# Group norms computed block by block inside the FFN phase of an encoder step

**Profiler page.** One profiled execution on the slowest core, in us unless ns is written; L12 is line 12 of the kernel. 1 busy time (PEld: TensorE's weight loads), 2 busy tenths in 40 slices (PEclk: granted clock), 3 DMA queues, 4 the chain that ended last, 5 costly groups with the idle time before them and its releaser, 6 DMA issues.

```text
span 2529.9 us, 32602 instructions
## 1 busy us (share of the span) xinstructions
PE 2347.8 (93%) x12571; PEld 2132.0 (84%) x12571; DVE 984.5 (39%) x2006; ACT 983.7 (39%) x1610; POOL 1170.1 (46%) x563
## 2 busy tenths in 40 slices
PE   6999916889956999999999999999999999999998
PEld 6999914445536999999999999999989999999998
DVE  3787874248463423233242243231243222242222
ACT  4555412247632433334342344332333333343432
POOL 3544484005204455555545544444444445555554
PEclk9999958899967999999999999999999999999999
DMA  5554400200234443436434345333344334344443
GB/s 142 141 138 125 93 6 5 1 16 2 27 137 140 131 133 116 130 107 183 140 109 117 108 141 153 109 101 108 104 147 144 101 99 117 106 134 132 127 128 104
DMA packets 533471, 272.14 MB, mean 108 GB/s; under 512 B 95116, under 2 KB 527045, under 8 KB 533317
## 3 DMA queue, kind: packets, MB, share of 16 engines
q1 hardware_dynamic: 533317, 270.06, 37.7%
HBM read 252.65 MB, written 17.43 MB: 107 GB/s over the span
## 4 chain that ended last, share of the span: by engine, by line
PE 68%; DVE 1%; DMA 0%; SPq 0%; issue 0%; ACT 0%; DVEq 0%; ACTq 0%
PE ffn_bank L138 22%; PE ffn_bank L139 22%; PE ffn_bank L140 22%; PE ffn_bank L2287 1%; PE ffn_bank L2191 1%; DMA ffn_w_raw<-in_w_out 0%; DVE ffn_xm_lo L2024 0%; PE ffn_bank L2212 0%; SPq L1799 0%; DVE ffn_xf_lo L2088 0%; DVE ffn_xT L2036 0%; DVE ffn_bank L2057 0%; DVE ffn_yrow L2107 0%; DVE ffn_bank L2079 0%; ACT ffn_xm_hi L1913 0%
## 5 line engine op out<-in xcount | busy, mean ns | idle before, releaser
L1892 POOL TENSOR_TENSOR ffn_w_lo<-ffn_w_raw,ffn_w_hi 128x1024 fp32r<-128x1024 f32 (+1 forms) x380 | 888.9, 2341 | 868.0 <-ACT ffn_w_hi L1901 867.7
L138 PE MATMUL ffn_bank<-ffn_xf_hi,ffn_w_hi 128*128 128x386 f32 (+5 forms) x1760 | 625.7, 355 | 6.1 <-DVE ffn_xf_lo L2088 6.1
L139 PE MATMUL ffn_bank<-ffn_xf_lo,ffn_w_hi 128*128 128x386 f32 (+5 forms) x1760 | 622.4, 354 | 0.0
L140 PE MATMUL ffn_bank<-ffn_xf_hi,ffn_w_lo 128*128 128x386 f32 (+5 forms) x1760 | 621.3, 353 | 0.0
L1901 ACT ACTIVATE ffn_w_hi<-ffn_w_raw 128x1024 fp32r<-128x1024 f32 (+1 forms) x380 | 391.5, 1033 | 583.2 <-PE ffn_bank L140 340.2
L138 PEld LDWEIGHTS ffn_bank<-ffn_xf_hi,ffn_w_hi 128*128 128x128 f32 x1760 | 331.5, 188 | 22.5 <-issue 7.0
L139 PEld LDWEIGHTS ffn_bank<-ffn_xf_lo,ffn_w_hi 128*128 128x128 f32 x1760 | 332.4, 189 | 12.4
L140 PEld LDWEIGHTS ffn_bank<-ffn_xf_hi,ffn_w_lo 128*128 128x128 f32 x1760 | 331.9, 189 | 12.2
L138 PE MATMUL ffn_bank<-ffn_h_hi,ffn_w_hi 128*128 128x384 f32 (+2 forms) x880 | 311.7, 354 | 3.6 <-DVE ffn_xT L2036 3.6
L140 PE MATMUL ffn_bank<-ffn_h_hi,ffn_w_lo 128*128 128x384 f32 (+2 forms) x880 | 309.9, 352 | 0.0
L139 PE MATMUL ffn_bank<-ffn_h_lo,ffn_w_hi 128*128 128x384 f32 (+2 forms) x880 | 309.5, 352 | 0.0
(11 more groups left out here) (353 smaller groups left out, 2919.4 us busy)
## 6 DMA issues: line engine op xcount, KB each, us to landing
ffn_w_raw<-in_w_gate SPq DMA_DIRECT2D x220, 256.0 KB, 3.3
ffn_w_raw<-in_w_up SPq DMA_DIRECT2D x220, 256.0 KB, 3.2
ffn_w_raw<-in_w_down SPq DMA_DIRECT2D x160, 256.0 KB, 3.2
pin_w_raw<-in_w_in SPq DMA_DIRECT2D x120, 256.0 KB, 3.4
ffn_w_raw<-in_w_out SPq DMA_DIRECT2D x160, 128.0 KB, 2.8
ffn_w_raw<-in_w_down SPq DMA_DIRECT2D x80, 192.0 KB, 2.7
mixed<-z_t SPq DMA_DIRECT2D x40, 208.0 KB, 2.3
pin_xrow<-in_x_prompt SPq DMA_DIRECT2D x15, 512.0 KB, 5.7
```

The costliest lines, as they stand in the source:

```text
L138: pe.matmul(out, w_hi, x_hi, start=first, stop=False)
L139: pe.matmul(out, w_hi, x_lo, start=False, stop=False)
L140: return pe.matmul(out, w_lo, x_hi, start=False, stop=last)
L1892: pool.tensor_tensor(w_lo[n % 3][:, 0:c], w_raw[n % 2][:, 0:c], w_hi[n % 3][:, 0:c].bitcast(F32), ALU.subtract).then_inc(s_lo, 1)
```

**Old kernel.**

| | us |
|---|---|
| median of 3 runs | 2531.32 (2530.31 to 2531.7) |
| profiled execution | 2531.72 |
| its span, first to last instruction | 2529.9 |
| TensorE busy | 2347.8 (93%) |
| VectorE busy | 984.5 (39%) |
| ScalarE busy | 983.7 (39%) |
| GpSimd busy | 1170.1 (46%) |
| mean granted clock of TensorE | 0.963 of full speed |

**Task.**

```python
o_a = jax.nn.silu(layernorm(a, p['conv_a_ln_g'], p['conv_a_ln_b']))
mixed = jnp.concatenate([rmsnorm(o_a, g[:D_CONV]),
                         rmsnorm(o_b, g[D_CONV:D_CONV + D_ATTN]),
                         rmsnorm(o_c, g[D_CONV + D_ATTN:])], axis=-1)
x = x + mixed @ p['w_out']
h = rmsnorm(x, p['norm_ffn'])
gate, ffn_new = causal_dwconv(h @ p['w_gate'], ffn_past, p['ffn_conv_w'], p['ffn_conv_b'])
x = x + (jax.nn.silu(gate) * (h @ p['w_up'])) @ p['w_down']
```

**Change tried.** The stage `norm_groups` is taken out. A, C and B are written to `mix` without scaling: A in `ssm_prepare`, C at the start of attention and B by blocks while attention runs; the last of B follows the last attention step. `load_ahead`, which now also loads the features of the group norms, the first two weight units and the raw mixed rows of block 0 move into the attention stage, behind its prologue, into tiles at fixed addresses that the FFN stage goes on using.

In `out_and_ffn`, the statistics of a block are made from squares on ScalarE (`squares_c`, `squares_b`, `squares_a`, `squares_silu`, two, four, two and two instructions), which VectorE adds over the tiles of a group; the sum over partitions is one matmul against a tile of ones, which gives the sum in all partitions (`group_sum`, five per block). VectorE makes variance and reciprocal for all 128 partitions (`variance`, `inverses`), scales ten tiles (`staged`; two of A twice), and takes low halves tile by tile (`mixed_lo`). For block 0 this runs in one go ahead of `make_out`; for the others it is cut into hooks (`mix_hook`) between the hidden tiles of the block before. The k tiles of `make_out` are taken in the order C, B, A. `back` moves to tiles 1, 3, 5 and 7, and loads of the input rows and of the mixed rows take other places. Names: `mt` and `nv` are the working tiles, `ahead_a_raw` and `ahead_xm_hi` hold the raw rows.

```diff
         @block.sync
         def _(sp):
+            for t in range(2):
+                sp.dma_start(mix[t], Z[:, t * AW:t * AW + COLS]).then_inc(s_kept, 16)
+            sp.wait_ge(s_kept, 32)
             sp.wait_ge(s_bd, 1)
...
+            for t in range(2):
+                sp.dma_start(mix[6 + t], Z[:, z_at(T_C + t):z_at(T_C + t) + COLS]).then_inc(s_kept_c, 16)
             sp.wait_ge(s_rel, 1)
...
             sp.dma_start(out["new_v_s"][WINDOW - DEC:WINDOW, :], v_new[:]).then_inc(s_out, 16)
+            sp.wait_ge(s_bias, 4)
+            sp.wait_ge(s_normed, (QT + 1) * NPC)
+            load_ahead(sp, w, T, s_ahead)
+            for o in range(2):
+                load_out_columns(sp, w, T[f"w_raw{o}"][:].rearrange("p (k c) -> p k c", c=P), o, s_ahead)
+            sp.wait_ge(s_kept_c, 32)
+            load_mixed(sp, mix, T["xm_hi"][:].bitcast(F32), "C", 0, s_ahead)
+            load_mixed(sp, mix, T["a_raw"], "A", 0, s_ahead)
+            mixv = mix.rearrange("k p c -> p k c")
+            kept = 0
+            for b, (at, n, _) in enumerate(FBLK):
+                for begin, end in ((at, at + n),) if b + 1 < NB else ((at, at + n - P), (at + n - P, at + n)):
+                    sp.wait_ge(s_o, end // CHUNK)
+                    sp.dma_start(mixv[:, 2:6, begin:end], qv[:, :, begin:end]).then_inc(s_kept, 16)
+                    kept += 1
+                if b == 0:
+                    sp.wait_ge(s_kept, 16)
+                    for part in ("B0", "B1"):
+                        load_mixed(sp, mix, T["xm_hi"][:].bitcast(F32), part, 0, s_ahead)
+            sp.wait_ge(s_o, STEPS)
+            sp.dma_start(mixv[:, 2:6, SEQ:COLS], qv[:, :, SEQ:COLS]).then_inc(s_kept, 16)
             sp.wait_ge(s_out, 16 * 6)
+            sp.wait_ge(s_ahead, 16 * (AHEAD_LOADS + 8 + 5))
+            sp.wait_ge(s_kept, 16 * (kept + 1))
...
-def norm_groups(nc, w, Z, ident, mix, T):
...
+def load_mixed(sp, mix, to, part, b, sem):
+    at, n, sample = FBLK[b]
+    if part == "C":
+        wide = (n + (DEC if sample else 0)) // L
+        for k in (6, 7):
+            dst = to[:, k, 0:wide * L].rearrange("p (s c) -> p s c", s=L)
+            src = mix[k].rearrange("p (s c) -> p s c", s=L)
+            sp.dma_start(dst[:, :, 0:n // L], src[:, :, at // L:(at + n) // L]).then_inc(sem, 16)
...
                 y = out["y_prompt"] if kind == "p" else out["y_sample"]
                 sp.dma_start(y[at:at + r, :], yrow[j % 2][0:r, :]).then_inc(s_st[j % 2], 16)
-            load_mix(0, 0)
-            load_out(0, 0)
-            load_mix(0, 1)
-            load_out(0, 1)
-            load_mix(0, 2)
-            load_mix(0, 3)
             for o in range(2, KD):
...
                     load_gu(b, f)
-                    if more and f < RT[b + 1]:
-                        load_x(b + 1, f)
-                    if more and f in (2, 3, 6, 7):
-                        load_mix(b + 1, (2, 3, 6, 7).index(f))
-                    if b and 4 <= f < 4 + RT[b - 1]:
-                        store(b - 1, f - 4)
+                    if more and f in (1, 3, 6, 7) and (1, 3, 6, 7).index(f) < RT[b + 1]:
+                        load_x(b + 1, (1, 3, 6, 7).index(f))
+                    if more and f in (0, 2, 4, 5):
+                        load_mix(b + 1, {0: "C", 2: "A", 4: "B0", 5: "B1"}[f])
+                    if b and f % 2 == 0 and 0 <= f // 2 - 2 < RT[b - 1]:
+                        store(b - 1, f // 2 - 2)
...
+            def roots(b):
+                act.wait_ge(s_stat, 5 * b + 4)
+                for t in nv:
+                    act.activation(t[:, 0:width(b)], t[:, 0:width(b)], ACT.Sqrt).then_inc(s_groot, 1)
...
+            def mix_hook(b, f):
+                if f == 3:
+                    squares_c(b)
+                elif f == 7:
+                    squares_b(b)
+                elif f == 8:
+                    squares_a(b)
+                elif f == 12:
+                    roots(b)
+                elif f == 14:
+                    silu_a(b)
+                    mixed_hi(b, 0, 1)
+                elif f == 15:
+                    squares_silu(b)
+                elif f == 16:
+                    mixed_hi(b, 4, 5)
+                elif f == 18:
+                    mixed_hi(b, 6, 7)
+                    root_silu(b)
+                elif f == 20:
+                    mixed_hi(b, 8, 9)
...
-            for n in range(3):
-                hi(n)
-                mixed_hi(0, n)
-            mixed_hi(0, 3)
+            squares_c(0)
+            hi(0)
+            squares_b(0)
+            hi(1)
+            squares_a(0)
+            roots(0)
+            silu_a(0)
+            squares_silu(0)
+            mixed_hi(0, 0, 1)
+            mixed_hi(0, 4, 5)
+            root_silu(0)
+            mixed_hi(0, 6, 7)
+            hi(2)
+            mixed_hi(0, 8, 9)
...
+            def inverses(b):
+                n = width(b)
+                dve.wait_ge(s_groot, 4 * b + 3)
+                for t in nv:
+                    ins = dve.reciprocal(t[:, 0:n], t[:, 0:n])
+                ins.then_inc(s_grec, 1)
+                dve.wait_ge(s_grec, 2 * b + 1)
+            def staged(b, i, fac, by):
+                n, k = width(b), STAGED[i]
+                o, x, r = stage_of(i)[:, 0:n], unscaled(k)[:, 0:n], by[:, 0:n]
+                if k >= 6:
+                    o = o.rearrange("p (c s) -> p s c", s=L)
+                    x, r = (v.rearrange("p (s c) -> p s c", s=L) for v in (x, r))
+                dve.scalar_tensor_tensor(out=o, in0=x, scalar=fac, in1=r, op0=ALU.mult, op1=ALU.mult).then_inc(s_stage, 1)
...
+            def mix_hook(b, f):
+                if f == 3:
+                    sum_a(b)
+                elif f == 4:
+                    add_c(b)
+                elif f == 6:
+                    var_c_and_mean(b)
+                elif f == 7:
+                    add_b(b)
+                elif f == 9:
+                    var_b(b)
+                    add_a(b)
+                elif f == 11:
+                    var_a(b)
+                elif f == 13:
+                    inverses(b)
+                    staged_c_a(b)
+                elif f == 15:
+                    mixed_lo(b, 0, 1)
+                    staged_b(b, 0)
+                elif f == 16:
+                    add_silu(b)
+                elif f == 17:
+                    mixed_lo(b, 2, 3)
+                    staged_b(b, 1)
+                    var_silu(b)
+                elif f == 19:
+                    mixed_lo(b, 4, 5)
+                    staged_silu(b)
+                elif f == 20:
+                    mixed_lo(b, 6, 7)
...
+            def group_sum(b, i):
+                tile, bk, added, read = ((0, 0, 2, 0), (2, 1, 2, 0), (0, 0, 5, 1), (1, 1, 6, 2), (0, 0, 7, 3))[i]
+                pe.wait_ge(s_made, 1)
+                pe.wait_ge(s_gadd, 7 * b + added)
+                if read:
+                    pe.wait_ge(s_stat, 5 * b + read)
+                if b:
+                    pe.wait_ge(s_y, (3 * (b - 1) + (0, 0, 1, 1, 2)[i]) * KD)
+                pe.matmul(sum_b[bk][:, 0:width(b)], ones[:], mt[tile][:, 0:width(b)], start=True, stop=True).then_inc(s_gsum, 1)
+            def mix_hook(b, f):
+                if f == 5:
+                    group_sum(b, 0)
+                    group_sum(b, 1)
+                elif f in (8, 10, 17):
+                    group_sum(b, (8, 10, 17).index(f) + 2)
...
                 if i0 == 0:
                     pe.wait_ge(s_lo, n + 1)
+                    if o < 2 and g < 2 and b + 1 < NB:
+                        pe.wait_ge(s_stat, 5 * (b + 1) + 2 * (g + 1))
...
                         keep_left(0)
-                    if b and 1 <= f < 1 + RT[b - 1]:
-                        back(b - 1, f - 1)
+                    if more:
+                        mix_hook(b + 1, f)
+                    if b and f % 2 and f // 2 < RT[b - 1]:
+                        back(b - 1, f // 2)
...
-            attend(nc, w, Z, ident, rel_rows, out)
-            norm_groups(nc, w, Z, ident, mix, T)
+            attend(nc, w, Z, ident, rel_rows, mix, T, out)
         out_and_ffn(nc, w, mix, ident, T, out)
```

472 lines of the change are left out of this document (243 added, 229 removed).

**After the run.** Faster: a run takes 1.6% less time than it did.

| | kernel before | changed kernel |
|---|---|---|
| median time | 2531.24 us | 2490.59 us (2488.07 to 2492.57) |
| ratio | | 0.9839 (0.9822 to 0.9856) |
| profiled execution | 2531.7 us, span 2529.9 | 2488.07 us, span 2486.3 |
| predicted | | 2489.5 us (2477 to 2511), faster 0.93 |

The time came out 1.1 us from the forecast. The terms behind it did not all come out; several errors of 1 to 6 us cancel, and the rest of this document is about them.

The account below looks back on a forecast made before the run. The prediction took TensorE to bound the dense FFN phase, after a 119.3 us hole where no engine is full. 2531.7 - 63 (hole) + 14.2 (sums) + 7 (stalls) = 2489.9, less 0.4: 2489.5 us, range 2477 to 2511.

Parts of the forecast that it names:

- sums over partitions: Dense phase, blocks 1 to 4: five added TensorE matmuls each, fully on the path, +14.2 us.
- stalls of the other hooks: Dense phase, hooks after tiles 7, 12, 17, 18 and 19: delayed weights make TensorE wait, +4.7 us.
- What bounds it: FFN phase from 831 us on: TensorE is full, so an instruction added there costs its full length.
- Removed and start of FFN: Between attention and first output column: 119.5 us removed; FFN begins at 669.8, 3 us for last store and block start.
- The chain: Block 0's statistics ahead of the first output column: one serial chain of about 52 us, bounded by 46 and 60.
- Low clock: Behind the first output column: some 4 us of the next column run at half clock, 1.5 us more.
- The part on DMA: Loads of C in pieces of 192 to 224 bytes: 1.8 us a load, inside the slack of a weight.
- The mechanism after tile 13: Dense phase: reciprocals and scalings on VectorE delay the weight split; TensorE waits 1.2 us in block 0, 1.1 in block 1.
- The lock: VectorE operations with two SBUF inputs and GpSimd exclude each other; 25 such operations a block, low end taken after tile 13.
- The rival (25 to 36 us): Dense phase: two-input VectorE operations mostly wait for GpSimd, 25 to 36 us in place of 7; 2508 to 2519, chance 0.16.
- a late start: Start of FFN: block 0's store or load not landed, chain 10 to 20 us later, 2500 to 2510; chance 0.06.
- weights that stay behind: Dense phase: weights fall behind for good; slower from 12.2 us of waiting a block, 2543 at 15 us; chance 0.05.

Follow-up runs that it names:

- e4: Changed kernel with each group-statistics sum over partitions in the dense phase issued twice on TensorE; 2515.08 us, ratio 0.9888 to the kernel before.
- e8: Changed kernel with the first two weights and block 0's mixed rows loaded at the start of the FFN stage, not during attention; 2511.88 us, one run.
- e2: Changed kernel with GpSimd's first two weight halves held until VectorE has added the squares of A in block 0; 2501.12 us, ratio 0.9835.
- e3: Changed kernel with the load of the next block's C rows moved behind hidden tile 1's weights on SyncE; 2499.17 us, ratio 0.9824.
- e1: Changed kernel with the reciprocals and scalings after hidden tile 13 spread over tiles 12, 13 and 14; 2498.33 us, ratio 0.9826.
- e7: Changed kernel with tile 13's hook, in block 1 only, put behind tile 14's two small VectorE copies; 2501.72 us, one run.
- e5: The changed kernel unaltered, run again on the experiments' chip as base line; 2502.1 us, ratio 0.9841 to the kernel before.

**Why the prediction was right, point by point.**

| term | predicted | measured |
|---|---|---|
| attention ends earlier | 0 | -2.9 |
| attention's last copy to the first output column | -64.4 | -68.3 |
| low clock behind that column | +1.5 | 0 |
| first output column to the first product | 0 | +4.2 |
| sums over partitions | +14.2 | +14.2 |
| stalls in block 0 and block 1 behind tile 13 | +1.2 and +1.1 | +2.3 and +7.3 |
| stalls of the other hooks, and the rest | +4.7 | -0.1 |
| end of the last column | -41.7 | -43.3 |

*What bounds it* held: where TensorE doesn't wait, each added instruction costs its length; e4 measures 0.75 and 0.64 us a sum, the prices of the prediction. The 14.2 in the table is five sums a block at these prices and 0.70 in block 0, not a time read off by itself.

*Removed and start of FFN* held: the first transposes start 3.0 us after the end of attention's last copy (663.85 to 666.84), with no gap of loads. That attention ended 2.9 us earlier is not explained by the change; on the two chips of the experiments its end lies anywhere in some 3.7 us among seven kernels that are equal up to there (all but e8). The profiled execution is also the shortest of the four, 2.5 us under their median, so the median holds little of the 2.9.

*The chain* was 48.6 us from the start of the block, below the 50 to 56 foretold and inside its bounds of 46 to 60. The steps came out in the order written, most within half a microsecond; the largest difference is the last sum, turned pair and variance, 2.8 us (685.9 to 688.7) where 4.0 was put down. The two waits behind GpSimd that were in the sum are there and cost 4.0 us (e2).

*Low clock.* The low level (1.2 of 2.4 GHz) ended before the first column did and not behind it, so the 1.5 us were not paid. The stretches on both sides of 712 us (columns as in the earlier trace rows):

```profile
707.00:712.00 5.00, 4.81 (x15) 4.84 (x16) 4.90 (x7) 2.52 (x4) 2.27 (x1) 0.50 0.00 0
712.00:716.00 4.00, 3.12 (x18) 2.74 (x17) 2.67 (x5) 1.39 (x3) 0.09 (x1) 0.99 0.45 131
```

*First column to first product: the step that failed outright.* The part on DMA priced C's small pieces at 1.8 us, hidden, and stopped there. It did not say what that load waits for (the last output column, since it now lands in the tile being read) nor what is queued behind it on SyncE (tile 1's gate weight) and who waits for that (ScalarE, with the root behind). 4.2 us by the table, 5.4 by e3.

*Stalls in the dense phase.* The mechanism after tile 13 was right (e1 takes it away), its size came out for blocks 2 and 3 (nothing), was half in block 0 (1.2 foretold and 2.3 measured) and wrong for block 1 (1.1 and 7.3). In block 0 the wait that it named, for GpSimd's weight, is only 0.33 us; a larger one, 0.79 for VectorE's add behind tile 15, was not in the prediction. For block 1 the step scaled block 0's count by width. It missed the two copies ahead of ScalarE's convolution, which turn one late weight into two, and the clock: the 24 matmuls behind the pause take 7.19 us (1279.94 to 1287.13), the same 24 in e1 4.66 (1290.04 to 1294.70). The other hooks, given 4.7 us, cost nothing of their own. So 7 in total was near the 9.5 measured for a wrong reason.

*The lock* was weighed rightly but for block 0. VectorE's two-input operations in the dense phase are twice as long as one of the same size with an input in PSUM (second row; groups by form, busy us and mean ns):

```profile
L2107 DVE TENSOR_TENSOR ffn_xm_lo<-ffn_mt,ahead_xm_hi 128x448 fp32r<-128x448 f32 x16 | 20.6, 1324 | 0.0
...
L2202 DVE TENSOR_TENSOR ffn_xf_lo<-ffn_bank,ffn_xf_hi 128x448 fp32r<-128x448 f32 x16 | 9.9, 620 | 2.0 <-ACT ffn_xf_hi L1913 1.8
```

Yet blocks 2 and 3, with the same operations, lose nothing. The rival (25 to 36 us) would have needed them to hold a weight; they hold VectorE only, which has time there. In block 0, behind a tile that is late already, they do reach TensorE, through VectorE's add (0.79 us). The rivals of a late start and of weights that stay behind did not occur; after block 1's pause no later block is longer than its sums make it.

The forecast was thus near because -3.9 for the chain and -1.5 for the clock stood against +4.2 and +2.5 for the two kinds of stalls, 1.3 us in all; that these cancel is luck. In the profiled execution another -2.9 came in, which no run ties to the change. The range, drawn from the bounds of the chain and of the stalls, took this in; the queue on SyncE was in neither.

**What to carry to other kernels.**

When a load is given a new landing place, ask what it now waits for, what stands behind it on the engine that issues it, and who waits for that; the transfer's own length is the smaller question. When a long piece of work is hung behind a tile, walk through the next tile's first instructions on that engine in every variant of the loop: one 0.15 us copy that another engine waits for is as late as the whole piece. Work that hides only in slack is better cut into pieces below that slack: three reciprocals over three tiles cost 0.3 us in block 0 and 1.4 in block 1, in one tile 2.3 and 7.3.

**What the runs showed of the hardware.**

A pause of TensorE cost more than itself in one of two cases: after 4.05 us without a matmul (up to 1279.94, changed kernel) the granted clock was 0.50 in the next 4 us and 0.81 in the 4 after, and the 24 matmuls there took 2.5 us more than at full clock in e1; after 2.46 us (up to 1299.81, e7) it stayed at 1.00. And VectorE's low half of a mixed tile has a mean of 1.32 us in the dense phase, where the same operation with an input in PSUM takes 0.62. The profile counts this waiting as busy, as the sum of A shows, which lasts 2.52 us beside GpSimd and 0.55 without it (e5 and e2).
